# Hybrid attention layer: one query operand for two branches, a row of maxima from a repeated column, score products over 96 rows

**Trace summary.** The page is one execution under the profiler, slowest core; times in us unless marked ns, Lnnn a source line. Parts: engine busy times, 40 slices in busy tenths (PEclk is TensorE's granted clock), DMA queues, the critical chain, the costliest instruction groups (busy, mean ns, idle before and its releaser), DMA issues. The chain is left out here.

```text
span 3548.2 us, 42759 instructions
## 1 busy us (share of the span) xinstructions
PE 3275.4 (92%) x15308; PEld 2548.7 (72%) x15308; DVE 1518.4 (43%) x2824; ACT 998.4 (28%) x1652; POOL 1080.3 (30%) x615
## 2 busy tenths in 40 slices
PE   7999997578889889999998969999999999999999
PEld 7999997555545445555546848888788888888887
DVE  3113111145665676666543224335433543353333
ACT  3012000023333444444431012223222322232221
POOL 3222122142332322222001024444444444444442
PEclk9999998557788999999999979999999999999999
DMA  4223223110110100010004333222332242323321
GB/s 170 96 94 114 96 78 91 51 51 32 46 48 32 63 32 32 32 63 7 7 7 161 136 119 131 95 95 95 135 101 95 83 142 99 102 84 120 101 99 59
DMA packets 164983, 291.72 MB, mean 82 GB/s; under 512 B 19167, under 2 KB 126559, under 8 KB 162780
## 3 DMA queue, kind: packets, MB, share of 16 engines
q1 hardware_dynamic: 160252, 273.31, 22.6%
q10 hardware_dynamic: 4608, 16.78, 1.3%
HBM read 239.53 MB, written 50.53 MB: 82 GB/s over the span
## 5 line engine op out<-in xcount | busy, mean ns | idle before, releaser
L1758 POOL TENSOR_TENSOR mlp_down_lo<-mlp_down_raw,mlp_down_hi 128x2048 fp32r<-128x2048 f32 x64 | 298.4, 4663 | 749.5 <-ACT mlp_down_hi L1797 749.5
L1878 DVE TENSOR_TENSOR mlp_y<-mlp_acc,mlp_y 128x512 f32<-128x512 f32 x512 | 344.5, 688 | 199.9 <-PE mlp_acc L1956 195.0
L1956 PE MATMUL mlp_acc<-mlp_down_hi,mlp_f_hi 128*128 128x512 f32 x1024 | 402.2, 393 | 10.3 <-DVE mlp_y L1878 10.3
L1934 PE MATMUL mlp_up<-mlp_hT_hi,mlp_up_hi 128*128 128x512 f32 x1024 | 400.0, 391 | 2.5 <-DVE mlp_hT_lo L1900 2.5
L1956 PE MATMUL mlp_acc<-mlp_down_hi,mlp_f_lo 128*128 128x512 f32 x1024 | 400.0, 391 | 0.0
L1956 PE MATMUL mlp_acc<-mlp_down_lo,mlp_f_hi 128*128 128x512 f32 x1024 | 400.0, 391 | 0.0
L1934 PE MATMUL mlp_up<-mlp_hT_lo,mlp_up_hi 128*128 128x512 f32 x1024 | 399.7, 390 | 0.0
L1934 PE MATMUL mlp_up<-mlp_hT_hi,mlp_up_lo 128*128 128x512 f32 x1024 | 399.7, 390 | 0.0
L1865 DVE TENSOR_TENSOR mlp_f<-mlp_relu 128x512 f32<-128x512 f32 x128 | 134.5, 1052 | 601.5 <-ACT mlp_relu L1804 601.5
L311 PE MATMUL proj_acc<-proj_w_hi,proj_hT_hi 128*128 128x344 f32 x1152 | 371.1, 322 | 10.3 <-issue 9.8
L311 PE MATMUL proj_acc<-proj_w_hi,proj_hT_lo 128*128 128x344 f32 x1152 | 369.0, 320 | 0.0
(11 more groups left out here) (260 smaller groups left out, 5624.1 us busy)
## 6 DMA issues: line engine op xcount, KB each, us to landing
mlp_up_raw<-in_w_up SPq DMA_DIRECT2D x64, 1024.0 KB, 5.1
mlp_down_raw<-in_w_down SPq DMA_DIRECT2D x64, 1024.0 KB, 4.9
proj_w_raw<-in_w_in SPq DMA_DIRECT2D x18, 1376.0 KB, 6.3
z_scratch<-proj_z_out SPq DMA_DIRECT2D x144, 172.0 KB, 1.9
mix_z<-z_scratch SPq DMA_DIRECT2D x16, 1548.0 KB, 6.8
proj_x_tile<-in_x ACTq DMA_DIRECT2D x16, 512.0 KB, 3.9
mixed_scratch<-mix_mixed SPq DMA_DIRECT2D x16, 512.0 KB, 2.9
out_mixed<-mixed_scratch SPq DMA_DIRECT2D x16, 512.0 KB, 4.4
```

The source lines that it names most:

```text
L1758: nc.gpsimd.tensor_tensor(dn_lo[:, b, :, :], dn_raw[:, :, :], dn_hi[:, b, :, :].bitcast(F32), ALU.subtract).then_inc(dn_lo_done, 1)
L1878: nc.vector.tensor_tensor(y[:, yb, tt, cols], acc[i % AR][:, :], y[:, yb, tt, cols], ALU.add).then_inc(added, 1)
L1934: mm = nc.tensor.matmul(up_ps[t % 2][:, :], w[:, b, k, cols], h[:, k, :], start=k == 0 and w is up_hi and h is h_hi, stop=k == KT - 1 and ...
L1956: mm = nc.tensor.matmul(acc[i % AR][:, :], a[:, b, k, tt * P:(tt + 1) * P], w[:, b, k, c * BANK:(c + 1) * BANK], start=k == 0 and a is f_h ...
```

**Starting point.**

- time of the kernel, median of 3 runs: 3548.8 us (3538.61 to 3555.4)
- span of the profiled execution: 3548.2 us
- mean granted clock of TensorE, whole span: 0.941
- TensorE / VectorE / ScalarE / GpSimd busy: 3275.4 / 1518.4 / 998.4 / 1080.3 us
- mixing stage: about 719 to 1870 us of the span

**Computes.**

```
h = rms_norm(x); z = h @ W_in               # columns shared by three groups of heads
A: retention in chunks of 128 tokens        # 4 heads of 64
B: gated short convolution                  # width 3
C: sparse attention, 8 heads of 64 in 2 groups that share keys and values:
   q = rms_norm(q) * gain / 8
   cmp: softmax(q . k_cmp) over 127 compressed keys (32 tokens each, stride 16)
   imp = sum over heads of p_cmp @ overlap; the 8 best blocks of 64 keys are selected
   slc: softmax(q . k) over the selected blocks, causal
   win: softmax(q . k) over the last 256 keys
   o = g0 * cmp + g1 * slc + g2 * win
x = x + concat(A, B, C) @ W_out
x = x + relu(rms_norm(x) @ W_up)^2 @ W_down
```

**Patch.**

- **One query operand.** `qa_w` and `qa_s` become one tile `qa`. ScalarE makes two copies per fill in place of three. Both branches write their row of maxima to row 96 of `qa`, and the window's products read rows 64 to 95 with whatever selection stands there, against zeros in the keys.
- **Row of maxima.** The diagonal and its instruction on VectorE are gone, and `neg_max` is now of the one-pass format. In place of one product ones x diagonal with 512 columns there are four, one for each head: the stationary operand is one column of `neg_max` repeated 128 times, the moving one the identity (128 columns). The wait for the unit before moves in front of the scaling.
- **Products over 96 rows.** The compressed scores' first product (1332) and the window's maxima (1348) go over 96 rows of `qa` and not 64 of `qb`. Rows 64 to 95 of the keys are zeros: `ka_w` has them, and `keys_a` (`cmp_a`) gets them from a new memset.
- **Set-up.** The tile of ones and one memset of a query tile go. The identity is copied once to the one-pass format (`ident_r`) on ScalarE.

```diff
-        self.ones = m.sb("ones", [P, P], F32R)
+        self.ident_r = m.sb("ident_r", [P, P], F32R)
...
-        self.qa_w = m.sb("qa_w", [P, QR, NSA_HEADS, P], F32R)
-        self.qa_s = m.sb("qa_s", [P, QR, NSA_HEADS, P], F32R)
+        self.qa = m.sb("qa", [P, QR, NSA_HEADS, P], F32R)
...
-            link(nc.gpsimd.memset(consts.ones[:, :].bitcast(F32), 1.0))
...
-            for t in (consts.qa_w, consts.qa_s):
-                link(nc.gpsimd.memset(t[64:, :, :, :].bitcast(F32), 0.0))
+            link(nc.gpsimd.memset(consts.qa[64:, :, :, :].bitcast(F32), 0.0))
             link(nc.gpsimd.memset(consts.ka_w[64:, :, :].bitcast(F32), 0.0))
+            link(nc.gpsimd.memset(keys_a[64:, :, :].bitcast(F32), 0.0))
...
+            act.wait_ge(ident_in, 16)
+            nc.scalar.copy(consts.ident_r[:, :], ident[:, :])
...
                         nc.scalar.copy(qb[:, qr, h, :], bank)
-                        nc.scalar.copy(qa_w[0:HEAD, qr, h, :], bank[0:HEAD, :, :])
-                        nc.scalar.copy(qa_s[0:HEAD, qr, h, :], bank[0:HEAD, :, :]).then_inc(prep_read_act, 1)
+                        nc.scalar.copy(qa[0:HEAD, qr, h, :], bank[0:HEAD, :, :]).then_inc(prep_read_act, 1)
...
-                    q = qa_s if branch == SLC else qa_w
                     act.wait_ge(score_sum, n + 1)
-                    nc.scalar.copy(q[MAX_ROW:MAX_ROW + 1, qr, g * HPG:(g + 1) * HPG, :],
+                    nc.scalar.copy(qa[MAX_ROW:MAX_ROW + 1, qr, g * HPG:(g + 1) * HPG, :],
...
-                link(nc.vector.tensor_scalar(neg_max[:, branch, :], top[:, branch, :], MASKED / 10, -1.0,
-                                             ALU.max, ALU.mult))
                 if u >= 1:
                     dve.wait_ge(score_sum, plan.scores_n[u - 1, branch, "row"] + 1)
-                nc.vector.tensor_tensor(diag[branch][:, :, :], ident[:, :].unsqueeze(1).to_broadcast([P, HPG, P]),
-                                        bc(neg_max[:, branch, :], P), ALU.mult).then_inc(diag_ready[branch], 1)
+                nc.vector.tensor_scalar(neg_max[branch][:, :], top[:, branch, :], MASKED / 10, -1.0,
+                                        ALU.max, ALU.mult).then_inc(max_ready[branch], 1)
...
-                        nc.tensor.matmul(out, qb[0:HEAD, qr, g * HPG + h, :], cmp_a[0:HEAD, g, :],
+                        nc.tensor.matmul(out, qa[0:MAX_ROW, qr, g * HPG + h, :], cmp_a[0:MAX_ROW, g, :],
                                          start=False, stop=False, skip_group_check=True)
...
-                            mm = nc.tensor.matmul(bank[:, first * P:end * P], qb[0:HEAD, qr, g * HPG + h, :],
-                                                  ka_w[0:HEAD, g, slot * P:(slot + end - first) * P],
+                            mm = nc.tensor.matmul(bank[:, first * P:end * P], qa[0:MAX_ROW, qr, g * HPG + h, :],
+                                                  ka_w[0:MAX_ROW, g, slot * P:(slot + end - first) * P],
                                                   start=first == 0, stop=False, skip_group_check=True)
...
-                    pe.wait_ge(diag_ready[branch], u + 1)
-                    nc.tensor.matmul(score_ps[n % 2][:, :], ones[:, :], diag[branch][:, :, :],
-                                     start=True, stop=True).then_inc(score_sum, 1)
+                    pe.wait_ge(max_ready[branch], u + 1)
+                    for h in range(HPG):
+                        mm = nc.tensor.matmul(score_ps[n % 2][:, h * P:(h + 1) * P],
+                                              neg_max[branch][:, h:h + 1].to_broadcast([P, P]), ident_r[:, :],
+                                              start=True, stop=True)
+                    mm.then_inc(score_sum, 1)
```

More of the change, by code:

```diff
@@ L787, in mixers_phase @@
         m = Space(nc, stack, "mix")
-        ident, ident_bf, ones = consts.ident, consts.ident_bf, consts.ones
+        ident, ident_bf, ident_r = consts.ident, consts.ident_bf, consts.ident_r
         cmp_mask, causal, beyond = consts.cmp_mask, consts.causal, consts.beyond
@@ L792, in mixers_phase @@
         kz, zk, v_s, v_w = consts.kz, consts.zk, consts.v_s, consts.v_w
-        qa_w, qa_s, ka_s, ka_w = consts.qa_w, consts.qa_s, consts.ka_s, consts.ka_w
+        qa, ka_s, ka_w = consts.qa, consts.ka_s, consts.ka_w
         neg_half = m.sb("neg_half", [P, 16])
@@ L832, in mixers_phase @@
         top = m.sb("top", [P, 3, HPG])
-        neg_max = m.sb("neg_max", [P, 3, HPG])
-        diag = {SLC: m.sb("diag_selected", [P, HPG, P], F32R), WIN: m.sb("diag_window", [P, HPG, P], F32R)}
+        cmp_neg_max = m.sb("cmp_neg_max", [P, HPG])
+        neg_max = {SLC: m.sb("neg_max_selected", [P, HPG], F32R), WIN: m.sb("neg_max_window", [P, HPG], F32R)}
         cmp_weights = m.sb("cmp_weights", [P, HPG, P])
@@ L877, in mixers_phase @@
         cmp_weighted = m.sem("cmp_weighted")
-        diag_ready = {SLC: m.sem("diag_selected_ready"), WIN: m.sem("diag_window_ready")}
+        max_ready = {SLC: m.sem("max_selected_ready"), WIN: m.sem("max_window_ready")}
         score_sum = m.sem("score_sum")
@@ L1082, in _ @@
                         exp = nc.scalar.activation(cmp_weights[:, h, :], front_ps[:, h * P:(h + 1) * P], ACT.Exp,
[L1083 removed]
+                                                   bias=cmp_neg_max[:, h:h + 1], accum_out=cmp_sum[:, h:h + 1])
                     exp.then_inc(cmp_weighted, 1)
@@ L1201, in _ @@
                         dve.wait_ge(cmp_weighted, u)
-                    nc.vector.tensor_scalar(neg_max[:, CMP, :], top[:, CMP, :], MASKED / 10, -1.0,
+                    nc.vector.tensor_scalar(cmp_neg_max[:, :], top[:, CMP, :], MASKED / 10, -1.0,
                                             ALU.max, ALU.mult).then_inc(cmp_max_ready, 1)
@@ L1221, in _ @@
                     dve.wait_ge(select_sum, u + 1)
-                    nc.vector.tensor_copy(qa_s[64:64 + NBLK, qr, g * HPG:(g + 1) * HPG, :],
+                    nc.vector.tensor_copy(qa[64:64 + NBLK, qr, g * HPG:(g + 1) * HPG, :],
                                           front_ps[64:64 + NBLK, BANK - P:].unsqueeze(1)
@@ L1360, in _ @@
                         own = i // 4 == c
-                        mm = nc.tensor.matmul(bank[:, 0:keys], qa_s[0:96, qr, g * HPG + h, :],
-                                              ka_s[0:96, g, 4 * c * P:4 * c * P + keys],
+                        mm = nc.tensor.matmul(bank[:, 0:keys], qa[0:MAX_ROW, qr, g * HPG + h, :],
+                                              ka_s[0:MAX_ROW, g, 4 * c * P:4 * c * P + keys],
                                               start=True, stop=not own, skip_group_check=True)
@@ L1394, in _ @@
                     if branch == WIN:
-                        ka, kb, cols, qa = ka_w, kb_w, slice(j % WR * P, (j % WR + 1) * P), qa_w
+                        ka, kb, cols = ka_w, kb_w, slice(j % WR * P, (j % WR + 1) * P)
                         mask = {i: causal[:, :], i - 2: beyond[:, :]}.get(j)
                     else:
-                        ka, kb, cols, qa = ka_s, kb_s, slice(j * P, (j + 1) * P), qa_s
+                        ka, kb, cols = ka_s, kb_s, slice(j * P, (j + 1) * P)
                         mask = causal[:, :] if j == i else None
```

**Effect.** New time over old: 0.9737, so faster.

| | before | changed |
|---|---|---|
| median (range) | 3549.8 us (3538.6 to 3555.4, 4 runs) | 3456.0 us (3454.1 to 3461.7, 4 runs) |
| span of the profiled execution | 3548.2 us | 3459.8 us |

The ratio is 0.9737, with a 95% interval of 0.9722 to 0.9752: 93 us faster, where 80 were forecast (3468) and the range was 3415 to 3530.

What follows compares the result with a forecast made beforehand. TensorE was taken to set the pace in the mixing stage, busy 1027.6 of 1151 us. Terms -29 - 18 + 13 - 19 - 4 - 23 = -80 from 3548 gave 3468 us, range 3415 to 3530.

Steps and rivals of the forecast that it cites:

- Compressed scores, 29: Compressed scores over 96 rows (1332, 32 units): weight loads overlap, 1.15 us saved a unit, 37 in all, 29 taken.
- window maxima, 18: Window maxima over 96 rows (1348, 128 of them): overlapped load saves 0.27 us each, 35 at most, half taken, 18.
- clock, 23: Mixing stage: a third of 230 us at the lower clock goes with denser or fuller products, -23 us, bounds 0 and -52.
- The step that took 25 of the 37 + 35 us off again as waits: Compressed scores and window maxima: some savings come back as waits for other late work, so 37 became 29, 35 became 18.
- Four products in place of one, +13: Row of maxima: four 128-column products at 0.11 us replace one 512-column product of 0.24, +0.20 us each, +13 in all.
- Diagonal left out, -19: Row of maxima: ready 0.73 us earlier on VectorE, net 0.54 earlier, for 36 waits of TensorE, -19 us.
- VectorE's 44 us less of work lie under TensorE and are priced at nothing: Diagonal's work on VectorE: its removal counted as 0 under TensorE's cover; without cover worth at most 44 us.
- One query operand, -4: Query copies: 32 ScalarE copies of 0.58 us go, shortening TensorE's prep waits, -4 us, 0 at least, 19 at most.
- the rows have no part: Rival for the 64-row products: two results in one accumulation or short columns keep loads back; 3534 us, chance 0.12.
- the four loads not overlapped: Rival, slower: the row's four loads at 0.255 us each cost TensorE +50 us; 3590 us, chance 0.06.
- hidden anyway: Rival: TensorE reaches reductions and exponentials sooner and waits; a third of load and clock savings, 3514 us, chance 0.17.
- Clock all but restored: Rival: all of 1332's and 1348's savings realised and -52 us from the clock; -134 in all, 3414 us, chance 0.10.

**Why the prediction was right.**

The direction, the place and nearly the size were right. By its own steps:

- *Compressed scores, 29, and window maxima, 18, and clock, 23*: shown together as 58 (alone) and 57 (undone), against 70. The spacings came out to 0.04 us (1.07 for 1.11, 0.41 for 0.42). Singly they are 28 and 24, each with whatever clock came with it. The step that took 25 of the 37 + 35 us off again as waits was right in kind and about in size: 18 to 24 us came back. By the estimate from the executions' clocks, 9 to 13 of the 58 are the clock's and 45 to 48 the loads', near the 47 of the forecast, and the clock's share of the whole change is some 18 and not 23. This division is not shown: a kernel with the loads covered and the clock held was not made. Of the prediction's two reasons for a better clock, fuller products have nothing for them here, since 65 rows did as well as 96.
- *Four products in place of one, +13*: 3 us by the medians (3488.0 with four, 3485.3 with one), and the intervals rule out neither 0 nor 13. The four take 0.59 us, more than the 0.24 of one product of 512 columns, and TensorE's busy time was 7 us longer with them, in one profile of each. How much of that waits took up was not tried apart.
- *Diagonal left out, -19*: the earlier maxima are worth 13, somewhat less. But the step "VectorE's 44 us less of work lie under TensorE and are priced at nothing" failed: the work was worth 18. The text named 44 as the price without the cover, and nearly half of it was due. An engine at 61% in a list that all engines follow in order isn't covered in each place. All of the 18 us are waits of TensorE; the reductions that free the two banks of maxima, which the work stood in front of, have 2 or 3 of them, and where the rest arises stays open. So the row gave 27 to 29 and not 6. This is the term that was mis-sized. It is 21 to 23 us too little and outweighs the 12 too many for the 96 rows; that the sum came within 13 us of the measured gain is in part the luck of two errors with opposite signs.
- *One query operand, -4*: the row alone gives 27 and the row with it 36, the rows alone 58 and with it 64. 6 to 9 us, at the edge of the intervals.
- The sum of what was measured singly: 58 + 27 + 6 to 9 = 91 to 94, against 93 in all. That the parts help or hinder each other doesn't show beyond the intervals.

Of the rivals, *the rows have no part* falls with the 64-row kernels, *the four loads not overlapped* with the spacing in the changed row (0.59 for four), and *hidden anyway* with the gain of 58 us, where it allowed a third of the savings; but it is right in so far as the 96 rows alone made the waits longer by 18 to 24 us. *Clock all but restored* falls too: it allowed 60 us at the lower level in the stage, and the second profile has 163. What the Trainium skill has in "TensorE: Matmul & The Clock Gate", section "LDWEIGHTS (loading the stationary operand)", that a load costs the same over 32 rows as over 128, holds for the duration of a load here (0.18 us over 64 rows, 0.19 over 96 and 128). That section doesn't speak of the cover, and the loads' saving was in the cover.

**What to carry to other kernels.**

Compare the start of each weight load with the start of the product before it: where they differ by the whole product, TensorE is "busy" and doesn't stream. Products over 64 rows next to longer ones are worth a try over 65 or more, with rows of zeros (here one was enough), or grouped. And don't price work taken off an engine at nothing because that engine is busy for 60% of the time: where all engines follow one list, the bound engine may wait for it in many small places. A kernel that keeps the work and nothing else of the old way gives the price.

**What the runs showed of the hardware.**

- A change of rows between 64 and more holds a weight load back behind the running product: a spacing of 0.255 us where they alternate, against 0.11 with 65 or 96 rows beside 128, and 0.66 us in all for four in a row over 64. Fewer rows than 64 were not tried. It isn't the only thing that does: the bf16 loads of the masks (1349) start at 1150.59, 0.17 us after product 1343, in the changed kernel too.
- A weight load from one column repeated 128 times takes 0.19 us, as one from 128 columns, and overlaps as they do: the loads of the row's products start 0.11 us apart.
- Two executions of the same kernel had the lower clock for 203 and 184 us of the same 381. Over 37 executions each us at the lower level went with 0.30 us of time.
